# Encoder layer with attention and a recurrence on 8 cores: the projection's stores on SyncE's queue, a new order of all engines, and down weights cast in column strips

### Which function is being tuned?

```python
u = rms_norm(h, norm_mix)
q, k, v, xl, gl = split(u @ w_in)              # 512 | 128 | 128 | 512 | 512
q, k = rope(rms_norm(q)), rope(rms_norm(k))    # 8 query heads, 2 kv heads of 64
attn = softmax(q @ k.T / 8) @ v                # no mask
xc = centred_depthwise_conv(xl)                # 4 taps
y = rg_lru(xc, forward) + rg_lru(xc, backward) # gates: sigmoid of block-diagonal matmuls
lru = y * gelu(gl)
h = h + concat(rms_norm(attn), rms_norm(lru)) @ w_out
u = rms_norm(h, norm_ffn)
h = h + (silu(u @ w_gate) * (u @ w_up)) @ w_down   # 2816 wide
```

### What does the change do?

The stores of projection results (`st`) are started by SyncE in place of GpSimd. The load of the gate weights `Wg`, started behind one of those stores before, now follows the last loads of `w_in`. The casts of `w_down` keep their bytes, and each of the eight DMAs walks its 128 x 2816 block as four strips of 704 columns. The constants that order the plan have new values throughout; those not shown have only new values too.

```diff
 KINDS = {
-    ... "u2": ("DVE", 0.596), ... "st": ("POOL", 0.552), "tap0": ("POOL", 1.95), "both": ("POOL", 2.8)
+    ... "u2": ("DVE", 0.72), ... "st": ("SP", 0.1), "tap0": ("POOL", 2.064), "both": ("POOL", 3.152)
-RANK = {'xss': 0, ... 'u': 3.83, ... 'u2': 2, 'gs': 0, ... 'st': 1.6, ... 'lrs': 6.4, ...}
+RANK = {'xss': -3.3, ... 'u': 5.5, ... 'u2': 8.52, 'gs': -4.21, ... 'st': -2.48, ... 'lrs': 2.92, ...}
-EARLY = 56
-SINGLE = 110
-LAG = 0.2105
+EARLY = 54
+SINGLE = 102
+LAG = 0.2
-KB_PER_US = 236.1789
+KB_PER_US = 229.0752
-SHIFT = {... 42 entries}
+SHIFT = {... 52 entries}
-RELEASE_EARLY = 0.1162
-PACE = 3.2554
-C1_AT = ((0, 4), (0, 20), (1, 20), (2, 20))
+RELEASE_EARLY = 0.0652
+PACE = 2.8766
+C1_AT = ((0, 6), (0, 20), (1, 20), (2, 6))
-PACE_FROM = 183
+PACE_FROM = 125
-W_IN_AT = 18.2063
-W_IN_STEP = 1.7269
-LATER = {('out', 'wcast'): 12.31, ... ('lro', 'lrs'): 6.08, ...}
-CAST_ROOM = 7.8605
-CAST_STEP = -1.4356
+W_IN_AT = 12.5234
+W_IN_STEP = 1.0155
+LATER = {('out', 'wcast'): 8.15, ... ('lro', 'lrs'): 0, ...}
+CAST_ROOM = 5.197
+CAST_STEP = 0.1802
-AGE = 0.0228
-FEAR = 0.284
+AGE = 0.025
+FEAR = 0.4981
@@ gpsimd
                             starts(q.at(engine.dma_start(out=w_in_bf[:, fc], in_=w_in[fc])), w_in_in[fc])
-                elif kind == "st" and item[2] >= 6:
-                    s, c = divmod(g, 4)
-                    m, fc = 8 * g + item[2] - 6, FC_ORDER[item[2]]
-                    dst = (xl_d[s][fc - 6] if fc < 10 else gl_d[s][fc - 10])[:, c * 512:c * 512 + 512]
-                    q.wait_ge(staged, m + 1)
-                    starts(q.at(engine.dma_start(out=dst, in_=stg[m % 4])), stg_out[m % 4])
-                    if (g, item[2]) == (0, 10):
+                    if k == 7:
                         starts(engine.dma_start(out=Wg, in_=w_rgi), wg_in)
-                elif kind == "st":
-                    ...
                 elif kind == "wcast":
                     src, dst, sem, _ = cast_rows(item[1], item[2])
-                    starts(engine.dma_start(out=dst.rearrange("(a p) c -> p a c", p=128),
-                                            in_=src.rearrange("(a p) c -> p a c", p=128)), sem)
+                    if item[1] == "wd":
+                        src, dst = (w.rearrange("p (a c) -> a p c", a=4) for w in (src, dst))
+                    else:
+                        src, dst = (w.rearrange("(a p) c -> p a c", p=128) for w in (src, dst))
+                    starts(engine.dma_start(out=dst, in_=src), sem)
@@ sync
+                elif kind == "st" and item[2] >= 6:
+                    ... (the same five lines)
+                elif kind == "st":
+                    ... (the same four lines)
```

More of the change, by code:

```diff
@@ L95 @@
 KINDS = {
[3 rows of a table removed]
[L99 to L107, removed]
[3 rows of a table added]
+    "qr": ("ACT", 1.35), "exp": ("ACT", 1.02), "tanh": ("ACT", 0.63), "decay": ("ACT", 1.1), "root": ("ACT", 1.1),
@@ new lines @@
+    "mr": ("ACT", 1.416), "hr": ("ACT", 1.35), "hsq": ("ACT", 0.59), "gt": ("ACT", 0.755), "u": ("DVE", 0.72),
+    "qm": ("DVE", 1.42), "rot": ("DVE", 0.72), "o": ("DVE", 1.25), "sums": ("DVE", 0.3), "tap": ("DVE", 1.6),
+    "gx": ("DVE", 1.6), "rx": ("DVE", 1.3), "scan": ("DVE", 2.45), "lro": ("DVE", 1.3), "att": ("DVE", 0.7),
+    "msq": ("DVE", 1.4), "mnm": ("DVE", 0.72), "ra": ("DVE", 0.72), "hadd": ("DVE", 0.802), "u2": ("DVE", 0.72),
+    "gs": ("DVE", 0.72), "ff": ("DVE", 0.658), "hd": ("DVE", 0.72), "st": ("SP", 0.1), "tap0": ("POOL", 2.064),
@@ L108 @@
+    "cast": ("POOL", 1.4), "square": ("POOL", 2.4), "both": ("POOL", 3.152), "wcast": ("POOL", 0.6), "hs": ("POOL", 0.431),
+    "x": ("SP", 0.079), "rope": ("SP", 0.106), "q": ("SP", 0.1), "os": ("SP", 0.2), "sl": ("SP", 0.1), "rs": ("SP", 0.106),
+    "cl": ("SP", 0.108), "zg": ("SP", 0.112), "lrs": ("SP", 0.1), "rec": ("SP", 0.105), "res": ("SP", 0.3),
     "attl": ("SP", 0.2),
 }
-RANK = {'xss': 0, 'pj': 6.5, 'qy': 1.15, 'qz': 2, 'score': 1, 'pv': 2.5, 'gate': 2, 'mss': 0.58, 'hss': 3.5, 'out': 3.99, 'gu': 8, 'dn': 5.5, 'xsq': 4.95, 'xr': 3.0, 'ev': 1, 'qr': 0, 'exp': 2, 'tanh': 2, 'decay': 4, 'root': 5.59, 'mr': 2.65, 'hr': 0.43, 'hsq': 3.5, 'gt': 2.76, 'u': 3.83, 'qm': 0.58, 'rot': 1, 'o': 0.94, 'sums': 3.0, 'tap': 5.5, 'gx': 2.5, 'rx': 3, 'scan': 0.5, 'lro': 6.03, 'att': 2.5, 'msq': 2, 'mnm': 0.5, 'ra': 0.5, 'hadd': 1, 'u2': 2, 'gs': 0, 'ff': -0.09, 'hd': 1.89, 'st': 1.6, 'tap0': 1.5, 'cast': 1.26, 'square': 0, 'both': 2.87, 'wcast': 1.47, 'hs': 3.85, 'x': -0.03, 'rope': 1.44, 'q': -0.52, 'sl': 0.5, 'os': 2.2, 'rs': 1.74, 'cl': -0.19, 'zg': 0, 'lrs': 6.4, 'rec': 4.55, 'res': -1.97, 'attl': 2.0}
+RANK = {'xss': -3.3, 'pj': 6.5, 'qy': 1, 'qz': 1.35, 'score': 1.09, 'pv': 2.5, 'gate': 2, 'mss': 0.5, 'hss': 5.36, 'out': 5.18, 'gu': 8, 'dn': 5.5, 'xsq': 4.79, 'xr': 3.0, 'ev': 1.26, 'qr': 0.54, 'exp': 2, 'tanh': 2.46, 'decay': 4, 'root': 3.9, 'mr': 1.75, 'hr': 0.61, 'hsq': 3.5, 'gt': 2.0, 'u': 5.5, 'qm': -0.48, 'rot': -0.75, 'o': 1, 'sums': 1.36, 'tap': 5.5, 'gx': 1.73, 'rx': 3.59, 'scan': -0.16, 'lro': 7.68, 'att': 3.22, 'msq': 3.0, 'mnm': -2.1, 'ra': -2.75, 'hadd': 2.3, 'u2': 8.52, 'gs': -4.21, 'ff': 0.82, 'hd': 2, 'st': -2.48, 'tap0': 1.5, 'cast': 1.08, 'square': 1.24, 'both': 5.41, 'wcast': 1.5, 'hs': 3.5, 'x': 1.06, 'rope': 0.11, 'q': 0.5, 'sl': -0.92, 'os': -0.49, 'rs': 2.27, 'cl': 1.48, 'zg': -2.1, 'lrs': 2.92, 'rec': 1.8, 'res': -1.51, 'attl': 2.0}
@@ L117 @@
 PJ_ORDER = (0, 1, 2, 6, 3, 7, 4, 8, 5, 9, 10, 11, 12, 13)
-EARLY = 56
-SINGLE = 110
-LAG = 0.2105
+EARLY = 54
+SINGLE = 102
+LAG = 0.2
 SWITCH = 1.3
-KB_PER_US = 236.1789
+KB_PER_US = 229.0752
 CAST_WD = ((), (), (), (), (), (), (), (('both', 0, 2, 0),))
-SHIFT = {('gx', 0): -2.65, ('o', 0): 2.26, ('res', 3): -2.33, ('gx', 1): 0.16, ('gt', 7): 2.04, ('hadd', 7): 0.55, ('both', 1): -3.44, ('q', 0): -1.95, ('out', 3): -0.36, ('rec', 3): 0.51, ('dn', 0): 0.32, ('pj', 0): 2.3, ('mnm', 3): -2.58, ('qm', 5): 0.4, ('root', 1): 0.52, ('gu', 5): -1.16, ('attl', 1): 5.78, ('cl', 0): 5.48, ('both', 0): 2.54, ('gt', 5): 0.17, ('mnm', 2): 0.04, ('o', 1): -5.67, ('dn', 6): -3.7, ('x', 5): -2.98, ('square', 1): 2.77, ('hsq', 5): -0.92, ('square', 0): 0.21, ('out', 4): 1.24, ('os', 0): -4.29, ('qm', 4): -0.88, ('att', 0): -5.07, ('msq', 0): 2.19, ('u2', 3): 1.58, ('hadd', 6): 1.24, ('u', 1): 0.64, ('hadd', 3): 0.95, ('tap0', 1): -0.18, ('gt', 2): -0.64, ('msq', 1): -0.86, ('mnm', 6): -1.59, ('res', 2): 1.76, ('x', 0): -2.66, ('msq', 2): -0.56}
+SHIFT = {('rec', 7): 1.91, ('lro', 0): 3.17, ('mnm', 2): -0.83, ('os', 1): -1.3, ('hadd', 4): 1.37, ('lro', 1): 0.62, ('zg', 1): 1.73, ('out', 0): 1.52, ('tap', 0): -3.59, ('score', 0): -3.03, ('tap0', 1): 1.91, ('x', 6): -2.44, ('rec', 1): -1.38, ('gx', 0): -1.08, ('res', 5): -1.9, ('msq', 4): 1.6, ('msq', 5): 2.85, ('cl', 0): 0.63, ('u', 2): -0.38, ('mnm', 3): 0.93, ('msq', 0): 3.29, ('hsq', 7): 0.99, ('dn', 5): 1.99, ('o', 1): 1.46, ('hsq', 2): -0.01, ('decay', 1): 3.06, ('pj', 5): 4.09, ('ev', 4): 4.1, ('zg', 0): -3.23, ('qm', 4): -3.16, ('q', 0): -6.89, ('res', 1): 6.17, ('u', 5): -5.27, ('both', 1): 1.47, ('attl', 3): -1.56, ('scan', 1): 3.37, ('rx', 0): 0.86, ('hsq', 5): 0.23, ('gt', 5): -1.68, ('q', 1): -1.65, ('u2', 0): 0.23, ('u', 4): 3.15, ('att', 6): -4.78, ('hadd', 5): -6.95, ('x', 5): -4.14, ('mnm', 4): -3.08, ('square', 0): 0.1, ('u', 7): -2.23, ('rx', 1): 0.84, ('hsq', 1): 1.89, ('tanh', 0): -0.07, ('x', 7): -0.94}
 RES0, RES1 = ('attl', 0, 3), ('out', 0, 7)
-RELEASE_EARLY = 0.1162
-PACE = 3.2554
-C1_AT = ((0, 4), (0, 20), (1, 20), (2, 20))
+RELEASE_EARLY = 0.0652
+PACE = 2.8766
+C1_AT = ((0, 6), (0, 20), (1, 20), (2, 6))
 def next_of(counts, item):
@@ L548, in order_all @@
     return [("consts",)] + [x for _, x in sorted(order, key=lambda e: e[0])]
-W_IN_AT = 18.2063
-W_IN_STEP = 1.7269
-LATER = {('out', 'wcast'): 12.31, ('gu', 'wcast'): 8.62, ('dn', 'wcast'): 6.7, ('sums', 'sl'): 6.74, ('sl', 'os'): 4.0, ('rs', 'sums'): 0, ('attl', 'rs'): 1.88, ('att', 'attl'): 2.0, ('lro', 'zg'): 2.21, ('lro', 'lrs'): 6.08, ('tap0', 'cl'): 3.28, ('square', 'lrs'): 1.39, ('o', 'os'): 0.33}
-CAST_ROOM = 7.8605
+W_IN_AT = 12.5234
+W_IN_STEP = 1.0155
+LATER = {('out', 'wcast'): 8.15, ('gu', 'wcast'): 9.78, ('dn', 'wcast'): 7.07, ('sums', 'sl'): 8.76, ('sl', 'os'): 3.69, ('rs', 'sums'): 0.14, ('attl', 'rs'): 0.61, ('att', 'attl'): 2.0, ('lro', 'zg'): 4.42, ('lro', 'lrs'): 0, ('tap0', 'cl'): 3.0, ('square', 'lrs'): 4.4, ('o', 'os'): 4.0}
+CAST_ROOM = 5.197
 CAST_AT = 54
-CAST_STEP = -1.4356
+CAST_STEP = 0.1802
 WORTH = 0.15
@@ L1434, in _ @@
                             starts(q.at(engine.dma_start(out=w_in_bf[:, fc], in_=w_in[fc])), w_in_in[fc])
-                elif kind == "st" and item[2] >= 6:
-                    s, c = divmod(g, 4)
-                    m, fc = 8 * g + item[2] - 6, FC_ORDER[item[2]]
-                    dst = (xl_d[s][fc - 6] if fc < 10 else gl_d[s][fc - 10])[:, c * 512:c * 512 + 512]
-                    q.wait_ge(staged, m + 1)
```

(17 more changed lines are left out.)

### Where does the old version spend its time?

How to read it: one execution, slowest core, us unless ns; L and a number is a source line. 1 busy time by engine, 2 the same in 40 slices (tenths; PEclk the granted TensorE clock), 3 DMA queues, 4 the chain that set the end, 5 groups by cost and what they waited for, 6 DMA issues and landing times.

```text
span 1870.4 us, 38109 instructions; the slowest of 8 cores (1853.5 to 1870.4 us)
## 1 busy us (share of the span) xinstructions
PE 1704.6 (91%) x15281; PEld 703.9 (38%) x15281; DVE 952.6 (51%) x1237; ACT 1096.8 (59%) x1371; POOL 264.2 (14%) x295
## 2 busy tenths in 40 slices
PE   5999868856798889889999999999999999999997
PEld 2444323211233333333333333444444444444443
DVE  2455565774636466362264632576654565343331
ACT  4677989898677987987779867453221131130110
POOL 2223334442001111210012100120000000000000
PEclk8999988877999999999999999999999999999999
DMA  9797799998553445463443643567896675755622
GB/s 176 206 232 196 148 170 154 153 143 174 180 157 103 124 127 177 126 204 113 126 144 98 203 133 104 169 215 227 241 298 181 195 232 154 239 152 173 178 66 84
DMA packets 152681, 312.14 MB, mean 167 GB/s; under 512 B 20416, under 2 KB 28864, under 8 KB 152256
## 3 DMA queue, kind: packets, MB, share of 16 engines
q1 hardware_dynamic: 130832, 248.22, 46.7%
q0 software_dynamic: 21680, 61.49, 16.3%
HBM read 282.64 MB, written 70.12 MB: 189 GB/s over the span
## 4 chain that ended last, share of the span: by engine, by line
PE 69%; ACT 11%; DMA 9%; issue 4%; DVE 3%; SPq 2%; POOL 0%; POOLq 0%; DVEq 0%; ACTq 0%
PE ps_all L991 33%; PE ps_all L993 14%; PE ps_all L1022 7%; ACT arena L1171 5%; PE ps_all L1050 5%; PE ps_all L1066 4%; DMA arena<-xT 3%; DMA arena<-rs_d 2%; DMA lr_d<-arena 2%; PE ps_all L1072 2%; ACT arena L1183 1%; ACT L1171 1%; DMA gl_d<-arena 1%; PE ps_all L1006 1%; ACT arena L1195 1%
## 5 line engine op out<-in xcount | busy, mean ns | idle before, releaser
L991 PE MATMUL ps_all<-arena 128*128 128x512 bf16 x3061 | 663.7, 379 | 0.2 <-DMA arena<-wg_s 0.2
L1171 ACT ACTIVATE arena<-ps_all 128x1024 bf16<-128x1024 f32 x512 | 499.2, 1031 | 98.6 <-PE ps_all L1050 96.5
L991 PEld LDWEIGHTS ps_all<-arena 128*128 128x128 bf16 x3061 | 299.2, 98 | 361.6 <-issue 1.7
L993 PE MATMUL ps_all<-arena 128*32 128x512 bf16 x6700 | 397.2, 382 | 12.2 <-DVE arena L1382 10.0
L1223 ACT ACTIVATE arena<-ps_all 128x512 f32<-128x512 f32 x176 | 105.4, 599 | 401.8 <-PE ps_all L991 355.1
L1382 DVE SCALAR_TENSOR_TENSOR arena<-arena,ps_all 128x512 f32<-128x512 f32 x176 | 120.7, 686 | 284.4 <-ACT arena L1223 284.3
L993 PEld LDWEIGHTS ps_all<-arena 128*32 128x32 bf16 x6700 | 180.3, 97 | 200.1 <-issue 29.1
L1050 PE MATMUL ps_all<-arena 64*128 64x512 bf16 x1024 | 171.8, 398 | 85.6 <-ACT arena L1171 84.7
L1022 PE MATMUL ps_all<-arena 128*128 128x512 bf16 x832 | 205.2, 394 | 7.2 <-DVE arena L1257 2.7
L1389 DVE SCALAR_TENSOR_TENSOR arena<-arena,ps_all 128x512 bf16<-128x512 f32 x176 | 120.9, 687 | 107.6 <-PE ps_all L993 66.3
L1066 PE MATMUL ps_all<-arena 128*32 128x512 bf16 x2048 | 165.4, 401 | 10.1 <-DVE arena L1279 9.5
(11 more groups left out here) (73 smaller groups left out, 1374.3 us busy)
## 6 DMA issues: line engine op xcount, KB each, us to landing
arena<-wg_s SPq DMA_DIRECT2D x176, 256.0 KB, 2.9
arena<-wu_s SPq DMA_DIRECT2D x176, 256.0 KB, 2.9
arena<-wd_s SPq DMA_DIRECT2D x128, 352.0 KB, 3.7
arena<-xT SPq DMA_DIRECT2D x64, 512.0 KB, 8.8
arena<-wo_s SPq DMA_DIRECT2D x64, 256.0 KB, 3.7
outT<-arena POOLq DMA_DIRECT2D x64, 256.0 KB, 3.8
xl_d<-arena POOLq DMA_DIRECT2D x32, 256.0 KB, 6.2
gl_d<-arena POOLq DMA_DIRECT2D x32, 256.0 KB, 9.8
```

Source lines behind the costliest of these rows:

```text
L991: return mm(out, lhsT=w, rhs=rhs, start=start, stop=stop)
L993: ins = mm(out[32 * f:32 * f + 32, :], lhsT=w[:, 32 * f:32 * f + 32], rhs=rhs, start=start, stop=stop)
L1171: q.at(act(out=Pb[i % NPB], in_=bank(pair(i)[0], 1024), func=AF.Exp, scale=0.125)).then_inc(exped, 1)
```

### How long did it take before?

| | before |
|---|---|
| median of 3 runs (lowest to highest), us | 1868.17 (1863.97 to 1872.67) |
| the profiled execution's own time, us | 1871.97 |
| its span on the slowest core, us | 1870.4 |
| spans of the 8 cores, us | 1853.5 to 1870.4 |
| mean granted clock of the cores | 0.960 to 0.968 |
| TensorE busy, us | 1704.6 (91%) |
| ScalarE busy, us | 1096.8 (59%) |
| VectorE busy, us | 952.6 (51%) |
| GpSimd busy, us | 264.2 (14%) |

### What was expected?

TensorE was taken to bound most of the kernel, busy 1704.6 of 1870.4 us. Gains of 9 us (freed GpSimd) and 4 us (front), less 4 us given back, made 9 us of 1868.17, so 1859 us, range 1840 to 1879.

### What happened to the run time?

Slower: a run takes 0.77% more time than it did.

| | before | after |
|---|---|---|
| median, us (lowest to highest) | 1870.42 (1863.97 to 1968.79) | 1885.03 (1884.87 to 1888.89) |
| ratio, 95% interval | 1 | 1.0077, 1.0057 to 1.0096 |
| the profiled execution's own time, us | 1871.97 | 1884.87 |
| its span on the slowest core, us | 1870.4 | 1883.3 |
| spans of the 8 cores, us | 1853.5 to 1870.4 | 1869.7 to 1883.3 |

The changed kernel is slower by 0.77%, about 14.4 us (0.0077 of 1870.42).

What follows compares the result with a forecast made beforehand.

Steps and rivals of the forecast that it cites:

- About 4 us for the front, where loads and stores no longer share a queue: Kernel's front: about 4 us gained as loads of w_in and gate weights and stores no longer share a queue.
- About a tenth of the 89.5 us of idle in 200 to 600 us, 9 us, by GpSimd work no longer held: In 200 to 600 us: 9 of TensorE's 89.5 idle us recovered, as GpSimd's work no longer stands behind stores.
- 4 us given back by loads that SyncE holds: In SyncE's order: stores whose data are late hold back the x loads behind them, a loss of 4 us.
- The strips move the same bytes and should give nothing: Down-weight casts: walking each block in strips moves the same bytes, so no gain by itself.
- The strongest way to end slower: New order places mixer work beside attention worse: 89.5 us idle in 200 to 600 grows 10 us, no gain elsewhere, 1878 us.

### Why was the prediction wrong?

It forecast 1859 us, 9 us faster; the time was 1885.03, 14.4 us slower by the ratio, and outside the range of 1840 to 1879.

- **Main cause.** The stores that left GpSimd's queue had been what held its weight casts back. With them gone, five casts and the gate-weight load start at 19.7 to 23.0 us, where they had started at 61.8 to 188.6 us. The new order has a part in the number: with only the stores moved, in the old order, the gate load and two casts start early and the next stand behind taps. The early transfers compete with the loads of x (18.7 us in place of 13.5 in the first 100 us on the slowest core) and with the first stores (gl 18.5 in place of 9.6). DMA engines are fully busy from 20 to 90 us (share 1.03 in place of 0.86), and TensorE does 8 to 14 us less of its work in the first 100. Held back and spread to about their old times, the changed kernel takes 1.0008 of the time before (0.9965 to 1.0051) in place of 1.0077. Started early in the kernel before, with no store moved, they cost 1.15%; there the stores stood behind them in one queue, so this is not the price of crowding alone.
- **"About 4 us for the front, where loads and stores no longer share a queue": the failed step.** It counted what the move took off the shared queue. The work behind the stores was seen only as work to be set free, a gain, and the weight casts among it got no price. The sign was wrong, and the size was 8 to 14 us. Nor did the loads of `w_in` gain from the move (19.5 us in place of 18.9). The profile before showed GpSimd standing 69.6 us before xl stores in the first 130 us; that was read as waste, and it was the casts' timing.
- **"About a tenth of the 89.5 us of idle in 200 to 600 us, 9 us, by GpSimd work no longer held": not seen.** GpSimd's waits before stores went to zero, but its wait for the data of its taps grew from 104.9 to 244.6 us. On the slowest core TensorE gained 4.4 us in 200 to 400 and lost 1.7 in 400 to 600. The kernel before with only the casts and the gate load started early moves the same way in both stretches, so the 4.4 us need not come from GpSimd. The old order with the stores moved and both side effects undone (the early start of the casts, the row form of the down casts) took 1.0018 (0.9983 to 1.0054): no net gain of 0.5%, which 9 us would have been.
- **"4 us given back by loads that SyncE holds": not measured by itself.** SyncE did stand 191.3 us before xl and gl stores in 600 us. The same run bounds what this costs, net of any gain, at 0.54%; its middle is 0.18%, about 3 us.
- **"The strips move the same bytes and should give nothing": wrong.** With rows again, the changed kernel took 1.0189 (1.0103 to 1.0275). Beside rows, in 391 to 435 us of the slowest core, the packets of GpSimd's queue average 15.0 KB (4.33 MB / 288), a SyncE store of 256 KB took 34.5 us as a median and one on the chain 44.5, and ScalarE waited 27.5 us for a buffer. Beside strips they average 0.41 KB (3.62 MB / 8763), the gl stores took 19.3 us, and SyncE's queue moved 2.95 MB in place of 1.60. With only the stores moved, in the old order and with rows, the kernel took 1.0196 (1.0161 to 1.0231). The strips are what makes the move of the stores bearable. The Trainium skill, page "DMA: Bandwidth & Descriptors", section "Queues, rings and completion order", says that each DMA engine takes turns between queues a whole packet at a time; by that rule larger packets in one queue leave the other less, and the trace agrees, with 1.60 MB beside the large packets and 2.95 beside the small.
- **The strongest way to end slower** was placed in mixer work beside attention. There is something in the numbers, 7.1 us less TensorE work in 600 to 1200 on the slowest core. But the kernel whose casts are spread keeps the new order, does as little there (554.1 to 564.9 us on the eight cores, 563.9 to 571.5 before) and has no loss to show, so this did not set the result.

What stays open: holding the casts without spreading them left 0.31% (0.09 to 0.53%), and whether the spreading or chance made the step from there to 0.08% is not separated. How the new order would do with stores on GpSimd and well-placed casts was not tried; with its own placement (casts at 62.1, 74.3, 79.1 and 104.3 us) it took 1.0106. Nor was the kernel before run with strips alone, so what they give while the stores stand in GpSimd's queue is not known.

### What carries over to other kernels?

Before an instruction is moved off a queue, list what stands behind it there without a wait of its own: the wait of the moved instruction was its schedule, and it needs a wait in its place. A background transfer with no wait of its own goes as soon as its queue reaches it, here at 20 us in place of 62 to 189. When stores move to another queue, look at what runs beside them in the old one: the size of its packets can matter where the bytes are the same, as here (1.0189 with rows, 1.0077 with strips).

### What did the runs show of the hardware?

- A cast of 704 KB in 128 rows lands sooner than the same cast in strips (30.0 us before, 37.0 us after, as medians), but does more harm to another queue. SyncE's gl stores of 256 KB land after 34.5 and 40.3 us beside rows (medians in two kernels), and after 19.3 and 13.2 us beside strips (the changed kernel, and the old order with its side effects undone).
- Issuing a strip-form cast occupies GpSimd longer: about 1.14 us each, against 0.52 us in rows.
- Transfers that were started together took longer each: the wo casts took 49.1 us to land (median, one queued behind the other) in place of 15.6, and the gate load, first in its group but behind the loads of w_in, 38.4 in place of 10.9.
